# Expert-gate stage: three bfloat16 products per token become one float32 product, and the gate scaling moves from GpSimd and VectorE to ScalarE

## The chip, the cores and the metric

The kernel runs on one NeuronCore of one Trainium2 chip. The metric is the device time of one execution in microseconds (us). Engines are named as in the profile: PE is TensorE (matmul) and PEld its weight loads, DVE is VectorE, ACT is ScalarE, POOL is GpSimd, SP issues most DMAs.

## What is computed

The program is one inference step of a two-layer decoder trunk over 264 tokens (256 of a prompt, 8 of a sample group). Each layer has a mixer (three branches, not touched here) and a product-key expert layer. Of that layer only this matters:

```
sc, ci = top_k(s1 + s2, 16)              # per token: 8 heads x 16 experts = 128 picks
e1 = i1[ci // 16];  e2 = i2[ci % 16]     # expert number = e1 * 128 + e2, both 0..127
gate = softmax(sc)
pre = x . down[e1 * 128 + e2]            # per pick
act = gelu(pre) * gate
out = sum over picks of act * up[e1 * 128 + e2]
```

The kernel does not gather. It computes `gelu(pre)` of all 16384 experts for all tokens and multiplies by a dense gate matrix, which is zero where an expert was not picked. For one token that matrix is G[e1, e2] = sum over the 128 picks of onehot(e1) * gate * onehot(e2): a product with the 128 picks as the contracted dimension, 128 columns of weights (e1) and e2 as the moving columns.

## The kernel before

All engines run their own hand-written instruction streams and meet at counting semaphores (`need`, `wait_ge`, `then_inc`). For each layer `l`, after the mixer, the expert layer runs in this order on PE:

- `down`: 128 steps n (one value of e2 each), 24 products of 264 columns each, in single-pass float32r (`DHL` holds a high and a low part, made by ACT and POOL). ACT takes the result through `gelu` into `ACTS[p = e1, n = e2, token]`. `ACTS` holds `HALF` = 64 values of e2, so the layer is done in two halves `hf`.
- the gate stage for half `hf`: `NB` = 33 blocks of `TB` = 8 tokens, four blocks in flight (`GB` = 4 buffers, PSUM banks 4 to 7).
- `up`: 32 groups g of two values of e2, 48 products of 264 columns each. In half 0 the `down` steps of half 1 are woven in between them.

So there are four gate stages: half 0 and half 1 of layers 0 and 1. Half 0 follows directly on the last `down` steps; half 1 follows on the last `down` steps that are woven into half 0's `up` loop.

For one block of 8 tokens in the gate stage before:

- DVE (`one_hot`) makes `OHE` (one-hot of e2, 64 x 8, bfloat16), `OH1` (one-hot of e1, 128 x 8, bfloat16) and the first of three gate-scaled copies, `OH2[:, b, 0]` = `OHE` times `GP[:, 0]`.
- POOL (its own `one_hot`) makes `OH2[:, b, 1]` and `OH2[:, b, 2]` with `GP[:, 1]` and `GP[:, 2]`.
- PE (`gates`) does 3 bfloat16 products for each token, 24 for a block, each 128 weight columns by 64 moving columns, accumulated into PSUM in the order (token, e2).
- DVE (`gated`) multiplies `ACTS` by the PSUM result. It reads `ACTS` in the order (token, e2), in which neighbours lie 264 elements apart.

`GP` is the gate split into three bfloat16 parts that add up to the float32 value. DVE makes it once for each layer from the transposed picks in PSUM (lines 1482 to 1494, five dependent steps for each of three token groups), and signals `et_evac`. POOL waits for `et_evac` before its first `one_hot`.

DVE keeps four blocks of one-hots ahead: `one_hot` for blocks 0 to 3, then `gated(n)` and `one_hot(n + 4)` in turn. In half 1 it starts as soon as its last `gather` before it is done, while PE is still in the last two `down` steps. The first `gated` waits for `gelu_done`. After the last `gated`, ACT's `up_hi` starts the `up` stage (`need("g_evac", ...)`).

ACT has nothing to do inside the gate stage before. In its program order the last `gelu` of the `down` steps stands ahead of that `need`.

All small operations go through helpers, so the profile shows them under the helper's line: L393 is `mm` on PE, L1100 `tt` on DVE, L821 `f` on ACT, L1601 the POOL `tensor_tensor` of `one_hot`, L1576 POOL's `down_lo`. `OH` in the profile stands for `OH1` and `OH2`.

Of the kernel before, what the change touches and what calls it, by code (L numbers as in the profile page):

```python
# [18 lines left out]
F32 = mybir.dt.float32  # L19
U32 = mybir.dt.uint32  # L20
BF16 = mybir.dt.bfloat16
# [83 lines left out]
def build(nc, d):  # L105
    ctx = ExitStack()
    with ctx:
        def sb(name, *shape, dt=F32):
            return ctx.enter_context(nc.sbuf_tensor(name, list(shape), dt))
# [107 lines left out]
        FR = mybir.dt.float32r  # L217
        ACTS = sb("ACTS", P, HALF, T)
        ET = sb("ET", P, 2, T, dt=BF16)
        GP = sb("GP", P, 3, T, dt=BF16)  # L220
        HHL = sb("HHL", P, 2, KD, T, dt=FR)
        DHL = sb("DHL", P, 2, 2, D_MODEL, dt=FR)
        topk_memory = ExitStack()
# [2 lines left out]
        topk_memory.close()  # L226

        gate_memory = ExitStack()
        OH1 = gate_memory.enter_context(nc.sbuf_tensor("OH1", [P, GB, NK, TB], BF16))
        OHE = gate_memory.enter_context(nc.sbuf_tensor("OHE", [P, GB, HALF, TB], BF16))  # L230
        OH2 = gate_memory.enter_context(nc.sbuf_tensor("OH2", [P, GB, 3, HALF, TB], BF16))
        IOTA = gate_memory.enter_context(nc.sbuf_tensor("IOTA", [P, NK, TB], BF16))
        gate_memory.close()
        UHL = sb("UHL", P, 2, 2, GRP, D_MODEL, dt=FR)
# [23 lines left out]
        PKR = qt[:, 0:2 * NK].rearrange("p (a b) -> p a b", a=2)  # L258
        SE1, SE2, SGA = (qt[:, 2 * NK + n * TOPK:2 * NK + (n + 1) * TOPK] for n in range(3))
        KEYS = ring[:, 4:6].rearrange("p s k m -> p (s k) m")  # L260
        RES = qt[:, 2 * NK + 3 * TOPK:2 * NK + 3 * TOPK + T]
        RAWD, RAWU = 6, 0

        names = """par_in smalls_in lb_in lb_exp mix_sq mix_ss mix_std h_ready shift_out z_mm z_evac xv_mm
# [126 lines left out]
        def _(pe):  # L391
            def mm(out, lhsT, rhs, start=True, stop=True):
                return pe.matmul(out, lhsT, rhs, start=start, stop=stop)  # L393
# [26 lines left out]
            for l in range(DEPTH):  # L420
# [344 lines left out]
                def gates(n, b, turn):  # L765

                    pe.wait_ge(S["g_evac"], turn + (n + 1))
                    pe.wait_ge(S["oh1_ready"], turn + (n + 1))
                    pe.wait_ge(S["oh_ready"], turn + (n + 1))
                    for t in range(TB):  # L770
                        for q in range(3):
                            ins = mm(bank[4 + b][:, t * HALF:(t + 1) * HALF], OH1[:, b, :, t],
                                     OH2[:, b, q, :, t], q == 0, q == 2)
                    ins.then_inc(S["g_mm"], 1)

                need("hlo_done", l + 1)
# [39 lines left out]
        def _(act):  # L816
# [13 lines left out]
            for l in range(DEPTH):  # L830
# [169 lines left out]
                def down_hi(n, b, slot, turn, on):  # L1000

                    act.wait_ge(dn_in[slot], (on + 1) * 16)
                    act.wait_ge(S["pre_mm"], turn + (l * NK + n + 1))
                    f(DHL[:, b, 0], ring[:, RAWD + slot].rearrange("p k e -> p (k e)"), ACT.Copy)\
                        .then_inc(S["dhi_done"], 1)
# [24 lines left out]
                for n in range(HALF - 8, HALF):  # L1030
                    if n == HALF - 8:

                        for tc in range(3):
                            need("sm_in", l * 3 + tc + 1)
                            ga = EG[tc][2] if tc < 2 else SGA[0:64]
                            f(ga, ga, ACT.Exp).then_inc(S["sm_exp"], 1)
                    if n == HALF - 6:

                        need("gs_done", l + 1)
                        for k, src in enumerate((SE1, SE2, SGA)):  # L1040
                            act.dma_start(EG[2][k][0:DEC].rearrange("p a b -> p (a b)"), src[0:64])\
                                .then_inc(S["packed_in"], 16)
                    gelu(n, n % 2, 0, 8, 0)
                    if n + 2 < HALF:
                        down_hi(n + 2, n % 2, (n + 2) % 4, 0, n4 + (n + 2) // 4)
                for hf in range(2):

                    need("g_evac", GB + (l * 2 + hf + 1) * NB)

                    def group(g, b, turn, i, more=True):  # L1050

                        down0 = HALF + 2 * g
                        if hf == 0:
                            for c in range(2):
                                down_hi(down0 + c, c, (2 * b + c) % 4, turn * 2, i + (n4 + (down0 + c) // 4))
                        if more:
                            up_hi(hf * NGRP + g + 1, 1 - b, turn, g + 1, i + (l * NGRP + hf * (NGRP // 2) + (g + 1) // 2))
                        if hf == 0:

                            act.wait_ge(S["alo_done"], turn + (l * 2 * NGRP + g + 3))  # L1060
                            for c in range(2):
                                gelu(down0 + c, c, i, 4, HALF)

                    up_hi(hf * NGRP, 0, 0, 0, l * NGRP + hf * (NGRP // 2))
                    with act.Fori(0, NGRP // 2 - 1) as i:
                        for b in range(2):
                            group(b, b, i * 2, i)
                    group(NGRP - 2, 0, 0, 0)
                    group(NGRP - 1, 1, 0, 0, False)
# [12 lines left out]
        def _(dve):  # L1082
# [5 lines left out]
            def step(ins):  # L1088

                steps[0] += 1  # L1090
                ins.then_inc(S["dve_step"], 1)
                dve.wait_ge(S["dve_step"], steps[0])
# [50 lines left out]
            for l in range(DEPTH):  # L1143
# [338 lines left out]
                for tc in range(3):  # L1482
                    m = P if tc < 2 else DEC
                    tcc = slice(tc * P, tc * P + m)
                    for k in range(2):
                        dve.tensor_copy(ET[:, k, tcc], bank[2 + tc][:, k * P:k * P + m])

                    gate = bank[2 + tc][:, 2 * P:2 * P + m]
                    step(dve.tensor_copy(GP[:, 0, tcc], gate))
                    step(tt(RES[:, tcc], gate, GP[:, 0, tcc], ALU.subtract))  # L1490
                    step(dve.tensor_copy(GP[:, 1, tcc], RES[:, tcc]))
                    step(tt(RES[:, tcc], RES[:, tcc], GP[:, 1, tcc], ALU.subtract))
                    ins = dve.tensor_copy(GP[:, 2, tcc], RES[:, tcc])
                done(ins, "et_evac", l + 1)
                for hf in range(2):
                    step(dve.tensor_copy(IOTA[:], over(cp("iota"), TB)))
# [2 lines left out]
                    def one_hot(n, b, turn):  # L1499

                        tok = bass.ds(turn * TB + n * TB, TB)
                        tt(OHE[:, b], rows(ET[:, 1, tok], HALF), IOTA[:, hf * HALF:(hf + 1) * HALF], ALU.is_equal)\
                            .then_inc(S["oe_ready"], 1)
                        tt(OH1[:, b], rows(ET[:, 0, tok], NK), IOTA[:], ALU.is_equal)
                        dve.wait_ge(S["oe_ready"], turn + (nb + n + 1))
                        tt(OH2[:, b, 0], OHE[:, b], rows(GP[:, 0, tok], HALF), ALU.mult).then_inc(S["oh1_ready"], 1)

                    def gated(n, b, turn):

                        dve.wait_ge(S["g_mm"], turn + (nb + n + 1 + GB))  # L1510
                        a = ACTS[:, :, bass.ds(turn * TB + n * TB, TB)].rearrange("p e t -> p t e")
                        tt(a, a, bank[4 + b][:, :].rearrange("p (t e) -> p t e", t=TB), ALU.mult)\
                            .then_inc(S["g_evac"], 1)

                    for n in range(GB):
# [44 lines left out]
        def _(pool):  # L1560
# [4 lines left out]
            for l in range(DEPTH):  # L1565
# [23 lines left out]
                for hf in range(2):  # L1589
                    if hf:  # L1590

                        pool.wait_ge(S["out_mm"], 2 * KD + (l * 2 + 1) * NGRP * KD)
                    nb = (l * 2 + hf) * NB

                    def one_hot(n, b, turn):

                        pool.wait_ge(S["g_mm"], turn + (nb + n + 1))
                        pool.wait_ge(S["oe_ready"], turn + (nb + n + 1))
                        for q in range(1, 3):
                            gate = rows(GP[:, q, bass.ds(turn * TB + n * TB, TB)], HALF)  # L1600
                            ins = pool.tensor_tensor(OH2[:, b, q], OHE[:, b], gate, ALU.mult)  # L1601
                        ins.then_inc(S["oh_ready"], 1)

                    with pool.Fori(0, NB // GB) as i:
                        for b in range(GB):
                            one_hot(b, b, i * GB)
                    one_hot(NB - 1, 0, 0)

                    def group(g, b, turn, more=True):
                        if hf == 0:  # L1610
                            for c in range(2):
                                down_lo(HALF + 2 * g + c, c, (2 * b + c) % 4, turn * 2)
                        if more:
                            up_lo(hf * NGRP + g + 1, 1 - b, turn)

                    up_lo(hf * NGRP, 0, 0)
                    with pool.Fori(0, NGRP // 2 - 1) as i:
                        for b in range(2):
                            group(b, b, i * 2)
                    group(NGRP - 2, 0, 0)  # L1620
                    group(NGRP - 1, 1, 0, False)
# [96 lines left out]
```

## Time and profile before

| what | us |
|---|---|
| median of 3 runs | 3499.61 (3493.25 to 3500.62) |
| the profiled execution, its own time | 3497.93 |
| span of its instructions | 3496.1 |
| PE busy | 3143.6 (90%) |
| PEld busy | 2866.0 (82%) |
| DVE busy | 2299.9 (66%) |
| POOL busy | 1364.9 (39%) |
| ACT busy | 903.8 (26%) |

A busy time is the sum over the whole span, across stages with different limits. What one stage is limited by has to be read inside that stage. A granted clock of 1.00 means that TensorE runs at 2.4 GHz, 0.50 that it runs at 1.2 GHz.

### The profile page before, as it was taken

What the parts mean: (1) busy time and instruction counts of PE and PEld (TensorE: products, weight loads), DVE (VectorE), ACT (ScalarE), POOL (GpSimd) and SP (SyncE); (2) the same over time, 40 slices, a digit from 0 to 9 for tenths busy, and PEclk for the clock granted to TensorE, in tenths of its full rate; (3) what the DMA queues carried; (4) which work ended last, traced back from release to release, by engine and by line L of the source; (5) the groups of instructions that cost most, each with busy time, mean ns of one, the idle gap of its engine ahead of it and who ended that gap; (6) DMA issues with size and microseconds to landing.
All of it is one profiled execution on the core that took longest, in us unless ns stands there. A gap on an engine that the chain in (4) does not pass through costs nothing.

```text
span 3496.1 us, 60625 instructions
## 1 busy us (share of the span) xinstructions
PE 3143.6 (90%) x22666; PEld 2866.0 (82%) x22666; DVE 2299.9 (66%) x3681; ACT 903.8 (26%) x1196; POOL 1364.9 (39%) x680
## 2 busy tenths in 40 slices
PE   7898669899999999989988886798899899999898
PEld 5676557689989999989967765577899899999897
DVE  1724753169896777988826257521898867779887
ACT  1211210034303444113302112100442044440232
POOL 0000010048776676753300001000687667677432
PEclk9996778999859999769999877599997599996799
DMA  4221301335405555114452122032453055550243
GB/s 176 84 74 53 109 27 61 145 111 170 153 0 165 184 175 180 40 56 162 142 182 73 61 77 85 28 121 85 140 173 120 32 171 177 179 174 12 86 166 120
DMA packets 94598, 395.78 MB, mean 113 GB/s; under 512 B 15074, under 2 KB 16610, under 8 KB 76964
## 3 DMA queue, kind: packets, MB, share of 16 engines
q1 hardware_dynamic: 86692, 379.21, 32.2%
q10 hardware_dynamic: 7808, 15.21, 1.4%
q8 instruction: 68, 1.11, 0.1%
q14 instruction: 30, 0.25, 0.0%
HBM read 385.47 MB, written 8.53 MB: 113 GB/s over the span
## 4 chain that ended last, share of the span: by engine, by line
PE 44%; issue 25%; DVE 19%; POOL 8%; ACT 1%; DVEq 1%; DMA 0%; ACTq 0%; POOLq 0%; SPq 0%
PE bank L393 44%; POOL DHL L1576 7%; DVE arena L1100 5%; DVE OH L1100 4%; DVE ACTS L1100 4%; DVE OHE L1100 2%; POOL arena L1572 1%; ACT arena L821 1%; DVE AHL L1100 1%; DVE xT L1100 1%; DVE UHL L1100 1%; DVEq L1100 1%; DVE arena L1200 0%; DMA arena<-arena 0%; DVE hT L1108 0%
## 5 line engine op out<-in xcount | busy, mean ns | idle before, releaser
L1576 POOL TENSOR_TENSOR DHL<-ring,DHL 128x1024 fp32r<-128x1024 f32 x256 | 633.8, 2491 | 852.3 <-ACT DHL L821 852.3
L393 PE MATMUL bank<-AHL,UHL 128*128 128x264 f32 x6144 | 781.8, 287 | 52.7 <-DVE AHL L1100 37.9
L393 PEld LDWEIGHTS bank<-AHL,UHL 128*128 128x128 f32 x6144 | 764.1, 190 | 64.6 <-issue 38.9
L393 PE MATMUL bank<-HHL,DHL 128*128 128x264 f32 x6144 | 773.1, 286 | 24.6 <-ACT DHL L821 13.7
L393 PEld LDWEIGHTS bank<-HHL,DHL 128*128 128x128 f32 x6144 | 759.0, 189 | 32.3 <-issue 16.4
L393 PE MATMUL bank<-hT,ring 128*128 128x264 f32 (+1 forms) x2496 | 591.7, 395 | 26.0 <-issue 13.2
L393 PEld LDWEIGHTS bank<-hT,ring 128*128 128x128 f32 x2496 | 472.8, 192 | 134.9 <-issue 33.7
L1100 DVE TENSOR_TENSOR xT<-xT,bank 128x264 f32<-128x264 f32 x1040 | 411.7, 424 | 248.3 <-PE bank L393 243.6
L1582 POOL TENSOR_TENSOR UHL<-ring,UHL 128x1024 fp32r<-128x1024 f32 x128 | 367.9, 2875 | 274.0 <-ACT UHL L821 274.0
L821 ACT ACTIVATE UHL<-ring 128x2048 fp32r<-128x2048 f32 x128 | 244.5, 1910 | 667.4 <-DVE ACTS L1100 419.8
L393 PE MATMUL bank<-OH 128*128 128x64 bf16 x3168 | 402.2, 302 | 15.1 <-POOL OH L1601 9.7
L393 PEld LDWEIGHTS bank<-OH 128*128 128x128 bf16 x3168 | 377.6, 146 | 39.2 <-issue 36.1
L1100 DVE TENSOR_TENSOR arena<-arena 128x128 f32<-128x128 f32 (+5 forms) x408 | 272.8, 711 | 204.3 <-ACT arena L821 152.7
L393 PE MATMUL bank<-arena 64*64 64x64 f32 (+7 forms) x3392 | 295.0, 275 | 119.5 <-DVE arena L1100 106.0
L393 PEld LDWEIGHTS bank<-arena 64*64 64x64 f32 (+3 forms) x3392 | 264.3, 182 | 159.3 <-DVE arena L1100 107.9
L1572 POOL TENSOR_TENSOR arena<-arena 128x512 f32<-128x512 f32 x28 | 38.7, 1383 | 886.5 <-DVE arena L1100 886.5
L1601 POOL TENSOR_TENSOR OH<-OHE,GP 128x512 bf16<-128x512 bf16 x264 | 327.1, 1258 | 91.8 <-DVE OHE L1100 90.3
L1100 DVE TENSOR_TENSOR UHL<-ring,UHL 128x1024 fp32r<-128x1024 f32 x128 | 277.6, 2168 | 102.5 <-ACT AHL L821 102.5
L821 ACT ACTIVATE arena<-bank 128x264 f32<-128x264 f32 (+6 forms) x228 | 101.4, 454 | 768.7 <-PE bank L393 709.0
L821 ACT ACTIVATE DHL<-ring 128x1024 fp32r<-128x1024 f32 x256 | 262.9, 1052 | 13.8 <-DMA ring<-down 9.3
L821 ACT ACTIVATE ACTS<-bank 128x264 f32 (+1 forms) x256 | 100.4, 392 | 621.3 <-PE bank L393 621.1
L1100 DVE TENSOR_TENSOR AHL<-ACTS,AHL 128x528 fp32r<-128x528 f32 x128 | 229.8, 1795 | 0.0
(120 smaller groups left out, 1989.8 us busy)
## 6 DMA issues: line engine op xcount, KB each, us to landing
ring<-down SPq DMA_DIRECT2D x256, 512.0 KB, 3.5
ring<-up SPq DMA_DIRECT2D x128, 1024.0 KB, 4.7
ring<-wm SPq DMA_DIRECT2D x100, 1024.0 KB, 4.9
arena<-hs ACTq DMA_DIRECT2D x2, 1280.0 KB, 7.8
o_hs<-arena ACTq DMA_DIRECT2D x2, 1280.0 KB, 4.5
arena<-cm SPq DMA_DIRECT2D x2, 1160.0 KB
arena<-rs ACTq DMA_DIRECT2D x2, 1024.0 KB, 7.8
o_rs<-arena ACTq DMA_DIRECT2D x2, 1024.0 KB, 7.1
```

Source lines behind the costliest of these rows:

```text
L393: return pe.matmul(out, lhsT, rhs, start=start, stop=stop)
L821: return act.activation(out, in_, fn, **kw)
L1100: return dve.tensor_tensor(out, a, b, op)
L1572: pool.tensor_tensor(AT_[:, c], AT_[:, c], (T5, VS)[c], ALU.add).then_inc(S["at_add"], 1)
L1576: pool.tensor_tensor(DHL[:, b, 1], ring[:, RAWD + slot].rearrange("p k e -> p (k e)"), DHL[:, b, 0].bitcast(F32), ALU.subtract).then_inc(S ...
L1582: pool.tensor_tensor(UHL[:, b, 1, 1], ring[:, RAWU + 2 * b + 1].rearrange("p k m -> p (k m)"), UHL[:, b, 0, 1].bitcast(F32), ALU.subtract) ...
L1601: ins = pool.tensor_tensor(OH2[:, b, q], OHE[:, b], gate, ALU.mult)
```

## The change

- For each token one product in native float32 replaces three in bfloat16. The trace shows a native float32 product as two weight loads and two matmuls, so a block goes from 24 of each to 16 of each.
- `OH1` becomes float32, laid out (token, e1). DVE makes it from `EF[:, 0]`, the float32 copy of e1, and the constant row of numbers.
- `OH2` (three bfloat16 copies) goes; `OHG` (one float32 copy, laid out (token, e2)) comes. ACT makes it: for each token one ACTIVATE with function Copy of `OHE[:, b, :, t]` (64 elements, 8 apart) whose scale is the per-partition column `EF[:, 1, tok]`, the gate. That is 8 ACTIVATEs for a block, 264 for a stage, written out without a loop. They stand in ACT's stream behind the last `gelu` and ahead of `need("g_evac", ...)`.
- POOL's `one_hot` goes, DVE's third operation in `one_hot` goes, and so does the split of the gate into `GP`; DVE copies e1 and gate to `EF` instead, with no steps that wait for each other.
- PE writes each token's 64 results 8 elements apart, so that PSUM lies in the order (e2, token). `gated` then reads `ACTS` and PSUM in that order, in runs of 8 tokens.
- `oh_ready`, which PE waits for, is now signalled by ACT; `oh1_ready` still by DVE, now after `OH1`.

```diff
@@ tensor, gates
-                        for q in range(3):
-                            ins = mm(bank[4 + b][:, t * HALF:(t + 1) * HALF], OH1[:, b, :, t],
-                                     OH2[:, b, q, :, t], q == 0, q == 2)
+                        ins = mm(bank[4 + b][:, :].rearrange("p (e t) -> p e t", t=TB)[:, :, t], OH1[:, b, t, :],
+                                 OHG[:, b, t, :])
@@ scalar, behind the last gelu of the down steps
+                need("et_evac", l + 1)
                 for hf in range(2):
+                    nb = (l * 2 + hf) * NB
+                    for n in range(NB):
+                        b = n % GB
+                        need("oe_ready", nb + n + 1)
+                        need("g_mm", nb + n + 1)
+                        for t in range(TB):
+                            tok = slice(n * TB + t, n * TB + t + 1)
+                            ins = f(OHG[:, b, t, :], OHE[:, b, :, t], ACT.Copy, scale=EF[:, 1, tok])
+                        ins.then_inc(S["oh_ready"], 1)
 
                     need("g_evac", GB + (l * 2 + hf + 1) * NB)
@@ vector, once a layer
-                    for k in range(2):
-                        dve.tensor_copy(ET[:, k, tcc], bank[2 + tc][:, k * P:k * P + m])
-
-                    gate = bank[2 + tc][:, 2 * P:2 * P + m]
-                    step(dve.tensor_copy(GP[:, 0, tcc], gate))
-                    step(tt(RES[:, tcc], gate, GP[:, 0, tcc], ALU.subtract))
-                    step(dve.tensor_copy(GP[:, 1, tcc], RES[:, tcc]))
-                    step(tt(RES[:, tcc], RES[:, tcc], GP[:, 1, tcc], ALU.subtract))
-                    ins = dve.tensor_copy(GP[:, 2, tcc], RES[:, tcc])
+                    dve.tensor_copy(ET[:, 1, tcc], bank[2 + tc][:, P:P + m])
+                    dve.tensor_copy(EF[:, 0, tcc], bank[2 + tc][:, 0:m])
+                    ins = dve.tensor_copy(EF[:, 1, tcc], bank[2 + tc][:, 2 * P:2 * P + m])
@@ vector, one_hot and gated
-                        tt(OH1[:, b], rows(ET[:, 0, tok], NK), IOTA[:], ALU.is_equal)
-                        dve.wait_ge(S["oe_ready"], turn + (nb + n + 1))
-                        tt(OH2[:, b, 0], OHE[:, b], rows(GP[:, 0, tok], HALF), ALU.mult).then_inc(S["oh1_ready"], 1)
+                        tt(OH1[:, b], over(EF[:, 0, tok], NK), rows(cp("iota"), TB), ALU.is_equal)\
+                            .then_inc(S["oh1_ready"], 1)
...
-                        a = ACTS[:, :, bass.ds(turn * TB + n * TB, TB)].rearrange("p e t -> p t e")
-                        tt(a, a, bank[4 + b][:, :].rearrange("p (t e) -> p t e", t=TB), ALU.mult)\
+                        a = ACTS[:, :, bass.ds(turn * TB + n * TB, TB)]
+                        tt(a, a, bank[4 + b][:, :].rearrange("p (e t) -> p e t", t=TB), ALU.mult)\
                             .then_inc(S["g_evac"], 1)
@@ gpsimd: one_hot and its loop are removed
```

## Rows read from the trace of the kernel before

**Rows 1.** Stretches inside two gate stages: window, us, busy time (instructions) by engine, clock, DMA.

```profile
943.50:1045.00 101.50, 98.43 (x778) 92.08 (x775) 100.78 (x125) 0.00 (x0) 77.84 (x63) 0.50 0.00 0
1435.00:1533.60 98.60, 96.31 (x763) 90.75 (x760) 97.65 (x122) 0.00 (x0) 75.22 (x61) 0.50 0.00 0
```

**Rows 2.** Timeline, one block: start, us, engine, line, tiles, shape, count [idle before].

```profile
956.67 0.41 DVE L1100 TENSOR_TENSOR OHE<-ET,IOTA 128x512 bf16<-128x512 bf16 x1
957.01 0.68 DVE L1100 TENSOR_TENSOR OH<-ET,IOTA 128x1024 bf16<-128x1024 bf16 x1
957.61 1.26 DVE L1100 TENSOR_TENSOR OH<-OHE,GP 128x512 bf16<-128x512 bf16 x1
958.79 1.13 DVE L1100 TENSOR_TENSOR ACTS<-ACTS,bank 128x512 f32 x1
...
957.32 2.45 POOL L1601 TENSOR_TENSOR OH<-OHE,GP 128x512 bf16<-128x512 bf16 x2 [0.71 <-DVE OHE L1100]
...
956.72 2.85 PEld L393 LDWEIGHTS bank<-OH 128*128 128x128 bf16 x24 [0.32 <-issue]
```

**Rows 3.** Native float32 products elsewhere: timeline, group by shape, and windows with their clock.

```profile
496.18 13.73 PEld L393 LDWEIGHTS bank<-arena 128*128 128x128 f32 x64 [3.76 <-DVE arena L1100]
...
496.00:509.50 13.50, 13.32 (x63) 13.32 (x63) 0.12 (x1) 0.00 (x0) 0.00 (x0) 0.50 0.00 1
...
L393 PE MATMUL bank<-arena 128*128 128x64 f32 x64 | 20.8, 429 | 0.0
...
257.00:317.00 60.00, 44.22 (x263) 36.56 (x264) 12.44 (x18) 4.60 (x10) 0.00 (x0) 0.50 0.04 10
...
719.90:723.00 3.10, 3.09 (x27) 3.10 (x28) 0.00 (x0) 1.25 (x3) 0.00 (x0) 1.00 0.00 0
```

**Rows 4.** Windows at the entry of two gate stages, columns as in the first group.

```profile
939.00:941.50 2.50, 0.06 (x1) 0.02 (x1) 2.50 (x3) 0.39 (x1) 2.36 (x2) 1.00 0.39 156
941.50:943.50 2.00, 1.99 (x17) 2.00 (x18) 2.00 (x4) 0.00 (x0) 1.62 (x2) 1.00 0.00 0
...
1425.30:1431.30 6.00, 6.00 (x51) 5.95 (x50) 5.74 (x8) 0.39 (x1) 4.04 (x4) 1.00 0.00 0
1431.30:1435.00 3.70, 3.70 (x33) 3.70 (x33) 3.70 (x5) 0.40 (x1) 3.18 (x4) 1.00 0.02 4
```

**Rows 5.** ACT operations: groups by shape (busy us, mean ns), and two in a row.

```profile
L821 ACT ACTIVATE arena<-bank 128x264 f32<-128x264 f32 x112 | 43.1, 391 | 380.2 <-PE bank L393 379.8
L821 ACT ACTIVATE arena<-bank,PAR 128x264 f32<-128x264 f32 x24 | 10.1, 483 | 1.0 <-PE bank L393 1.0
L821 ACT ACTIVATE topk<-topk 128x128 f32<-128x128 f32 x4 | 1.0, 302 | 0.0
...
L821 ACT ACTIVATE DHL<-ring 128x1024 fp32r<-128x1024 f32 x256 | 262.9, 1052 | 13.8 <-DMA ring<-down 9.3 <-issue 2.9
...
1048.71 1.99 ACT L821 ACTIVATE DHL<-ring 128x1024 fp32r<-128x1024 f32 x2
```

**Rows 6.** DVE operations in float32, groups by shape.

```profile
L1100 DVE TENSOR_TENSOR arena<-bank,arena 128x512 f32<-128x512 f32 x72 | 48.6, 688 | 41.3 <-PE bank L393 41.3
L1100 DVE TENSOR_TENSOR arena<-arena 128x1024 f32<-128x1024 f32 x18 | 21.9, 1224 | 0.5
```

**Rows 7.** Timeline at the edges of two gate stages: last gelu, last product's reader.

```profile
939.09 0.39 ACT L821 ACTIVATE ACTS<-bank 128x264 f32<-128x264 f32 x1 [2.53 <-PE bank L393]
...
1045.25 1.07 DVE L1100 TENSOR_TENSOR ACTS<-ACTS,bank 128x512 f32<-128x512 f32 x1 [0.97 <-PE bank L393]
...
1431.36 0.40 ACT L821 ACTIVATE ACTS<-bank 128x264 f32<-128x264 f32 x1 [2.47 <-PE bank L393]
...
1533.63 1.07 DVE L1100 TENSOR_TENSOR ACTS<-ACTS,bank 128x512 f32<-128x512 f32 x1 [0.98 <-PE bank L393]
```

**Rows 8.** Timeline, the gate's split ahead of the first stage.

```profile
931.73 2.45 POOL L1576 TENSOR_TENSOR DHL<-ring,DHL 128x1024 fp32r<-128x1024 f32 x1 [1.66 <-ACT DHL L821]
931.96 2.37 DVE L1100 TENSOR_TENSOR topk<-topk,GP 128x128 f32<-128x128 f32 x1
```

More of the change, by code:

```diff
@@ L219, in build @@
         ET = sb("ET", P, 2, T, dt=BF16)
-        GP = sb("GP", P, 3, T, dt=BF16)
+        EF = sb("EF", P, 2, T)
         HHL = sb("HHL", P, 2, KD, T, dt=FR)
@@ L228, in build @@
         gate_memory = ExitStack()
-        OH1 = gate_memory.enter_context(nc.sbuf_tensor("OH1", [P, GB, NK, TB], BF16))
+        OH1 = gate_memory.enter_context(nc.sbuf_tensor("OH1", [P, GB, TB, NK], F32))
         OHE = gate_memory.enter_context(nc.sbuf_tensor("OHE", [P, GB, HALF, TB], BF16))
-        OH2 = gate_memory.enter_context(nc.sbuf_tensor("OH2", [P, GB, 3, HALF, TB], BF16))
+        OHG = gate_memory.enter_context(nc.sbuf_tensor("OHG", [P, GB, TB, HALF], F32))
         IOTA = gate_memory.enter_context(nc.sbuf_tensor("IOTA", [P, NK, TB], BF16))
@@ L260, in build @@
         KEYS = ring[:, 4:6].rearrange("p s k m -> p (s k) m")
-        RES = qt[:, 2 * NK + 3 * TOPK:2 * NK + 3 * TOPK + T]
         RAWD, RAWU = 6, 0
@@ L1593, in _ @@
                     nb = (l * 2 + hf) * NB
[L1595 to L1607, printed above, removed]
                     def group(g, b, turn, more=True):
```

## The prediction

> **What bounds the kernel now.** The page's busy shares are averages over unlike stages, so I read the stage itself. The table of windows inside two gate stages [rows 1] shows DVE busy 100.78 of 101.5 us and 97.65 of 98.6 us. PE looks nearly as busy (98.43 and 96.31), but the timeline of one block [rows 2] tells them apart: DVE's four operations start at 956.67, 957.01, 957.61 and 958.79, each some 0.08 us before the one ahead of it ends. With the same overlap for the fourth (1.13) that is 0.34 + 0.60 + 1.18 + 1.05 = 3.17 us with no pause. PE loads its 24 weights in 2.85 us and then stands 0.32 us; POOL works 2.45 us and stands 0.71 us, until DVE's OHE comes. So DVE sets a pace of 3.17 us for a block, PE has 0.3 us to spare, and 33 blocks are 104.6 us. Measured from first product to last: 941.5 to 1045.2 is 103.7 us in half 0 [rows 4, 7], 1431.3 to 1533.6 is 102.3 us in half 1. There are four such stages, 412 us of the execution's 3497.9.
>
> Second, TensorE's clock. Both stages run at 0.50 (1.2 GHz) [rows 1]; each enters at 1.00 and falls 2 to 4 us later [rows 4]. The bfloat16 products don't feel it: in half 1 PE shows 33 in 3.70 us at 1.00 (those already running counted) [rows 4], and it loads for 24 in 2.85 us at 0.50 [rows 2]: 0.11 to 0.12 us each, either way.
>
> **DVE's block.** OHE stays at 0.34. OH1 becomes float32: 1024 elements take 1224 ns [rows 6], against 0.68 now; less the overlap of 0.08, 1.14 on the path. The scaled copy (1.18) goes. `gated` loses its long stride: 512 float32 elements from PSUM take 688 ns [rows 6] against 1.13 now, 0.61 on the path; the runs of 8 may keep some of the stride's price, so between 0.61 and 1.05. Sum 0.34 + 1.14 + 0.61 = 2.1 us (at most 2.5), down from 3.17.
>
> **ACT's block.** One scaling reads 64 elements. From 302 ns for 128 and 1052 for 1024 [rows 5] an element costs 0.84 ns, so 64 cost 248; a per-partition operand adds 483 - 391 = 92 [rows 5]: 340 ns. Two in a row take 1.99 us where one takes 1052 ns [rows 5], so the second starts about 0.1 us before the first's end: 0.24 us each. Eight last 7 x 0.24 + 0.34 = 2.0 us. Bounds: 1.25 us without the operand's price, 2.7 without overlap. No row shows ACT reading every eighth bfloat16 element; I take it as free, and price the contrary below.
>
> **PE's block, the term that decides.** A native float32 product is two weight loads and two matmuls: 32 products of this very shape, 128x128 by 64 columns, stand in the page as x64 [rows 3]. So a block has 16 pairs. What is one worth? With one moving column at clock 0.50, 64 weight loads take 13.73 us, about 0.213 us each (the last one's 0.1 us of tail left out), though there is nothing to stream [rows 3]: the load of 128 float32 columns is the limit. At 1.00, with 128 moving columns, 28 start in 3.10 us, 0.112 us [rows 3]. Hence 16 pairs are 3.41 us at 0.50 and 1.79 us at 1.00. The first is above today's 3.17, the second far below: the new products feel the clock that the old ones ignored.
>
> I take 0.50. The gate's entry gets worse. ACT's scalings stand behind the last `gelu`, which ends at 939.48 and 1431.76 [rows 7]. So the first product waits until about 0.1 us after eight scalings: 941.6 and 1433.9. In half 0 PE pauses 2.5 us, as it does today [rows 4], and today the clock falls 2 us after such a pause. In half 1 PE today runs on without any [rows 4]; a pause of 2.6 us is new. Once at 0.50 a stretch of native float32 products, PE busy 44.2 of 60 us, stayed there throughout [rows 3], and the products of [rows 1] did for 100 us.
>
> At 0.50 PE is the last to be ready: 3.41 against DVE 2.1 and ACT 2.0, with four buffers; a block's way back (gated, OHE, scaling) is some 3.2 us, and three other blocks of 3.41 cover it. No cover is left for PE: a pause of 0.1 us for each block (from 0; the 0.32 us of today is DVE's) would cost 132 x 0.1 = 13 us.
>
> The Trainium skill ("TensorE: Matmul & The Clock Gate", LDWEIGHTS) gives a weight load as its columns divided by 1.2 GHz, 107 ns for 128. The 0.213 us of [rows 3] disagrees for float32 at 0.50, and the row is what I take. By the rule a block would cost PE 1.7 us, and the case would be the second rival below.
>
> **The sum.** PE's products in a stage: 33 x 3.41 = 112.6 us, 0.3 for the last one's tail, less 1.0 for what is done at 1.00 before the fall (0 to 2.0, after [rows 4]) = 111.9.
> - Half 0: start +0.1, products 111.9 - 103.7 = +8.2, the last `gated` 0.69 instead of 1.07 [rows 7] = -0.4 (0 if the runs cost as the stride did). Sum +7.9.
> - Half 1: start 1433.9 instead of 1431.3 = +2.6, products 111.9 - 102.3 = +9.6, last `gated` -0.4. Sum +11.8.
> - The gate's split goes, 15 dependent steps for a layer. It ends before PE's last `down` step does, and ACT's wait behind the last `gelu` now sets the start: nothing gained. DVE's earlier float32 one-hots meet POOL's `down_lo` there, as a 2.37 us step does that waits out a POOL operation [rows 8]; if POOL is the one delayed, PE's last steps lose 0 to 2 us for a layer. I take 0.
> - POOL's scalings go: POOL is then idle, and nothing waits for it. ACT stood idle there; no queue or DMA issue stands behind its scalings but the `up` stage's first split, which waits for the last `gated` anyway. SP's queue isn't passed.
>
> Two layers: 2 x (7.9 + 11.8) = +39.4, so 3497.9 + 39.4 = 3537.3 for an execution like the profiled one. The runs' median lies 1.7 higher; I say 3538. The forecast's own bounds: head at 1.00 -4 to +4, ACT's start -3 to +3, PE's pauses 0 to +13, POOL 0 to +4, `gated` 0 to +1.6: 3530 to 3560.
>
> **Rivals.**
> 1. *A stage keeps 1.00.* Then PE's 1.79 is hidden and DVE's 2.1 to 2.3 (say 2.2) sets the pace: 33 x 2.2 + 1.8 for the first block = 74.4 us, 37.5 less than the forecast's 111.9. One such stage of four gives 3500, two 3463, all four 3388. It decides at the entry. For it: native float32 products with no pause run at 1.00 [rows 3], and so do half 1's first 33 products [rows 4]. Against it: the pause that ACT's place in the order makes before each stage.
> 2. *The load for 64 moving columns is shorter than for 1*, below 3.17 / 16 = 0.198 us at 0.50. At about 0.11 us DVE's pace rules whatever the clock: also 3388. Against it: the row with one column [rows 3], where nothing but the load is left.
> 3. *Results 8 elements apart slow the matmul.* At 0.50 a pass of 64 columns has its load's 0.213 us to hide in, so it must become more than that long to matter. Doubled pairs would be 0.43 us, 6.8 us a block: 113 us more for a stage, 3990. No row has a strided result. The Trainium skill ("PSUM — Partial Sum Buffer", Specifications) says that any non-contiguous pattern slows matmuls significantly; no run so far shows by how much.
> 4. *ACT's strided reads.* From 3.41 / 8 = 0.43 us a scaling ACT sets the pace; at 0.5 us a block is 4.0: 33 x 0.59 = +19 for a stage, 3616.
>
> That the change doesn't make one product of three would show as 24 pairs a block, and I see no way to it.
>
> **How the numbers follow.** The forecast 0.77; one stage at 1.00 0.05; two or more, or rival 2, 0.12; rivals 3 and 4 0.06. A measurement of this kernel tells about 0.2% (7 us) from no change: 3492.6 to 3506.6. Faster: 0.12. Same: 0.04 of the one-stage case. Slower: 0.77 + 0.06 + 0.01 = 0.84. The forecast's own range holds a little less than 8 in 10, so the range goes down to the one-stage case: 3498 to 3560.
>
> **What would show it.** Right: weight loads on `OH` tiles 0.213 us apart at clock 0.50 with no pauses, DVE and ACT with gaps in the gate stage, first products 2.5 us behind the last `gelu`'s start in every stage, stages of about 112 us. Wrong: a clock of 1.00 inside a stage, a pair below 0.2 us at 0.50, scalings above 0.3 us apart, or matmul pairs much longer than the load.

## The result: slower by 1.3%, with PE as the bound

| kernel | median of the runs, us | ratio to the kernel before |
|---|---|---|
| before | 3496.43 (3490.78 to 3500.62) | |
| after | 3540.27 (3539.65 to 3545.87) | 1.0129 [1.0115, 1.0143] |

The change costs 43.8 us; 39.4 were predicted (3538 us, range 3498 to 3560). The 4.4 us between the two are less than the kernel before differs from run to run (3490.78 to 3500.62). The profiled execution is the longest of the four (3545.87), so what follows is read inside the stages.

Windows of the kernel after: the pause ahead of the first gate stage, its start, and the inside of two stages. Columns: window, its length, busy time (instructions) of PE, PEld, DVE, ACT and POOL, granted clock, DMA share, GB/s.

```profile
932.80:935.80 3.00, 0.06 (x2) 0.07 (x1) 1.62 (x3) 2.94 (x10) 0.00 (x0) 1.00 0.47 172
935.80:939.00 3.20, 3.20 (x17) 3.20 (x17) 0.00 (x0) 3.20 (x12) 0.00 (x0) 0.53 0.00 0
950.00:1048.00 98.00, 98.00 (x462) 98.00 (x461) 57.75 (x81) 64.83 (x208) 0.00 (x0) 0.50 0.00 0
...
1441.00:1549.00 108.00, 108.00 (x508) 108.00 (x507) 63.92 (x89) 75.04 (x243) 0.00 (x0) 0.50 0.00 0
```

Against [rows 1], DVE's share falls from 99% to 59%, PE is busy without a gap, and the clock is the same 0.50 (1.2 GHz). 98 us hold 462 matmuls: 0.212 us each.

The timeline of one block says the same (start, length, engine, line, tiles, shape, count, idle time before):

```profile
999.88 4.60 PEld L392 LDWEIGHTS bank<-OHG,OH 128*128 128x128 f32 x21
...
1000.76 0.69 DVE L1108 TENSOR_TENSOR ACTS<-ACTS,bank 128x512 f32 x1 [1.26 <-PE bank L392]
1001.37 0.42 DVE L1108 TENSOR_TENSOR OHE<-ET,IOTA 128x512 bf16<-128x512 bf16 x1
1001.70 1.22 DVE L1108 TENSOR_TENSOR OH<-EF,CP 128x1024 f32<-128x1024 f32 x1
1001.82 2.49 ACT L819 ACTIVATE OHG<-OHE,EF 128x64 f32<-128x64 bf16 x8 [0.92 <-DVE OHE L1108]
1004.17 0.69 DVE L1108 TENSOR_TENSOR ACTS<-ACTS,bank 128x512 f32 x1 [1.25 <-PE bank L392]
```

From one `gated` to the next is 1004.17 - 1000.76 = 3.41 us, against 3.17 in [rows 2]. DVE's three operations start 0.61 and 0.33 us apart and the last takes 1.22: 2.16 us, then it waits 1.25 us for PE. ACT works 2.49 us and waits 0.92.

The edges of layer 0's two stages, the same columns: the last `gelu`, the first scalings, the first product, the last `gated`.

```profile
932.86 0.39 ACT L819 ACTIVATE ACTS<-bank 128x264 f32<-128x264 f32 x1 [2.90 <-PE bank L392]
933.15 3.66 ACT L819 ACTIVATE OHG<-OHE,EF 128x64 f32<-128x64 bf16 x12
935.76 1.07 PE L392 MATMUL bank<-OHG,OH 128*128 128x64 f32 x5 [2.94 <-ACT OHG L819]
...
1048.44 0.69 DVE L1108 TENSOR_TENSOR ACTS<-ACTS,bank 128x512 f32<-128x512 f32 x1 [2.73 <-PE bank L392]
...
1434.18 0.39 ACT L819 ACTIVATE ACTS<-bank 128x264 f32<-128x264 f32 x1 [2.47 <-PE bank L392]
...
1437.08 0.74 PE L392 MATMUL bank<-OHG,OH 128*128 128x64 f32 x5 [2.94 <-ACT OHG L819]
...
1549.37 0.69 DVE L1108 TENSOR_TENSOR ACTS<-ACTS,bank 128x512 f32<-128x512 f32 x1 [2.73 <-PE bank L392]
```

The last `gelu` and the last `gated` of layer 1's two stages, before (L821, L1100) and after (L819, L1108):

```profile
2670.83 0.39 ACT L821 ACTIVATE ACTS<-bank 128x264 f32<-128x264 f32 x1 [2.53 <-PE bank L393]
2777.11 1.07 DVE L1100 TENSOR_TENSOR ACTS<-ACTS,bank 128x512 f32<-128x512 f32 x1 [1.01 <-PE bank L393]
3162.64 0.39 ACT L821 ACTIVATE ACTS<-bank 128x264 f32<-128x264 f32 x1 [2.47 <-PE bank L393]
3264.88 1.07 DVE L1100 TENSOR_TENSOR ACTS<-ACTS,bank 128x512 f32<-128x512 f32 x1 [0.99 <-PE bank L393]
```

```profile
2696.80 0.39 ACT L819 ACTIVATE ACTS<-bank 128x264 f32<-128x264 f32 x1 [2.91 <-PE bank L392]
2811.70 0.69 DVE L1108 TENSOR_TENSOR ACTS<-ACTS,bank 128x512 f32<-128x512 f32 x1 [2.72 <-PE bank L392]
3198.07 0.39 ACT L819 ACTIVATE ACTS<-bank 128x264 f32<-128x264 f32 x1 [2.47 <-PE bank L392]
3312.84 0.69 DVE L1108 TENSOR_TENSOR ACTS<-ACTS,bank 128x512 f32<-128x512 f32 x1 [2.73 <-PE bank L392]
```

From the start of the last `gelu` to the end of the last `gated`, in us, with [rows 7] for layer 0 before:

| stage | before | after | difference | predicted |
|---|---|---|---|---|
| layer 0, half 0 | 107.23 | 116.27 | +9.0 | +7.9 |
| layer 0, half 1 | 103.34 | 115.88 | +12.5 | +11.8 |
| layer 1, half 0 | 107.35 | 115.59 | +8.2 | +7.9 |
| layer 1, half 1 | 103.31 | 115.46 | +12.1 | +11.8 |

The four make +42.0 of the 43.8. Outside them single executions differ both ways: up to the last `gelu` of the first stage 932.9 us against 939.1 before, from layer 0's last `gated` to the last `gelu` ahead of layer 1's first stage 1146.7 against 1136.1. The runs below in which ACT scales give 934.0 to 945.3 and 1136.0 to 1141.0 for these two stretches.

### The profile page after: what moved, and what is told of

Its sections match the earlier page's. It is cut to its first block, busy times and chain, and to the rows that moved or that the text cites. A ratio compares the mean times of both kernels' runs of the same rounds, so it can differ in the third digit from the quotient of the medians.

```text
span 3544.1 us, 58589 instructions
## 1 busy us (share of the span) xinstructions
PE 3189.9 (90%) x21610; PEld 2934.9 (83%) x21610; DVE 2156.8 (61%) x3525; ACT 1229.6 (35%) x2252; POOL 1040.1 (29%) x416
## 4 chain that ended last, share of the span: by engine, by line
PE 55%; issue 24%; DVE 9%; POOL 9%; ACT 2%; DMA 0%; ACTq 0%; DVEq 0%; POOLq 0%; SPq 0%
PE bank L392 55%; POOL DHL L1577 8%; DVE arena L1108 5%; POOL arena L1573 1%; ACT arena L819 1%; DVE AHL L1108 1%; DVE UHL L1108 1%; DVE xT L1108 1%; DVE arena L1208 0%; DMA arena<-arena 0%; DVE hT L1116 0%; ACT L819 0%; DVE arena L1281 0%; DVE arena L1288 0%; ACT OHG L819 0%
## 5 line engine op out<-in xcount | busy, mean ns | idle before, releaser
L1108 DVE TENSOR_TENSOR xT<-xT,bank 128x264 f32<-128x264 f32 x1040 | 411.7, 424 | 252.2 <-PE bank L392 247.5
L392 PE MATMUL bank<-OHG,OH 128*128 128x64 f32 x2112 | 448.6, 419 | 11.8 <-ACT OHG L819 11.7
L392 PEld LDWEIGHTS bank<-OHG,OH 128*128 128x128 f32 x2112 | 447.8, 331 | 12.7 <-issue 12.7
L1108 DVE TENSOR_TENSOR arena<-arena 128x128 f32<-128x128 f32 (+5 forms) x408 | 272.7, 711 | 206.8 <-ACT arena L819 155.0
L819 ACT ACTIVATE arena<-bank 128x264 f32<-128x264 f32 (+6 forms) x228 | 101.4, 454 | 762.9 <-PE bank L392 703.9
L819 ACT ACTIVATE OHG<-OHE,EF 128x64 f32<-128x64 bf16 x1056 | 326.3, 395 | 92.7 <-DVE OHE L1108 92.6
L819 ACT ACTIVATE UHL<-ring 128x2048 fp32r<-128x2048 f32 x128 | 244.4, 1909 | 291.1 <-PE bank L392 247.8
L1108 DVE TENSOR_TENSOR UHL<-ring,UHL 128x1024 fp32r<-128x1024 f32 x128 | 278.2, 2174 | 99.5 <-ACT AHL L819 99.5
L819 ACT ACTIVATE ACTS<-bank 128x264 f32 (+1 forms) x256 | 100.4, 392 | 628.8 <-PE bank L392 628.7
L819 ACT ACTIVATE DHL<-ring 128x1024 fp32r<-128x1024 f32 x256 | 262.9, 1052 | 11.6 <-DMA ring<-down 9.8
L1108 DVE TENSOR_TENSOR AHL<-ACTS,AHL 128x528 fp32r<-128x528 f32 x128 | 229.7, 1794 | 0.0
```

Source lines behind the costliest of these rows:

```text
L819: return act.activation(out, in_, fn, **kw)
L1108: return dve.tensor_tensor(out, a, b, op)
```

## The experiments

All start from the kernel after unless said otherwise; each ratio is to the kernel before, run on the same chip.

### What limits a pair: 32 columns instead of 64

```diff
-  mm(bank[4 + b][...][:, :, t], OH1[:, b, t, :], OHG[:, b, t, :])
+  mm(bank[4 + b][...][:, 0:HALF // 2, t], OH1[:, b, t, :], OHG[:, b, t, 0:HALF // 2])
```

> The kernel after with 32 instead of 64 moving columns in each gate product: half of the gate matrix is not computed. My theory: at 0.50 the weight load of 128 float32 columns is the limit of a pair, as the products with one moving column (0.213 us) had it, so the pairs stay 0.213 us apart, a block 3.41 us, the stage 112 us, and the time 3540 within 3 us. If streaming the columns were the limit, a pair would halve to 0.11 us, ACT's 2.45 us would set the pace, and the time would fall by some 116 us to 3424.

One execution took 3543.79 us, 0.8 us outside the 3 that I allowed and within the kernel after's own 3539.65 to 3545.87. A window inside the first stage, and PE's row of a timeline:

```profile
950.00:1048.00 98.00, 98.00 (x461) 98.00 (x461) 58.19 (x81) 65.96 (x213) 0.00 (x0) 0.50 0.00 0
...
999.90 4.67 PE L392 MATMUL bank<-OHG,OH 128*128 128x32 f32 x21
```

Half the columns, and the same count in 98 us: 461 against 462. At 0.50 the weight load is the limit, not the streaming.

### Does the load's price belong to the native product? Single-pass float32

Results side by side, as in the next run, and:

```diff
-  OH1 ... F32      OHG ... F32
+  OH1 ... FR       OHG ... FR
```

> The kernel after with both one-hots as single-pass float32 (one weight load and one matmul for a product instead of two), results side by side in PSUM and the last multiplication strided as in the kernel before. The gates are rounded to the single-pass format, so part of their accuracy is left out. A block has 8 pairs instead of 16. At 0.213 us each it costs PE 1.7 us, at 0.11 us 0.9: at either clock PE is no longer the bound. ACT's eight scalings (2.39 us) or DVE's three (0.34 + 1.14 + 1.05 = 2.5 us) are: 33 x 2.5 + 1.5 = 84 us a stage instead of 112, -112 us, 3428. The distance of the pairs inside a block at 0.50 tells whether the 0.213 us belongs to a load of 128 float32 columns or to the native product's pass. If the stage stays at 112 us, the two passes are not what bounds it.

One execution took 3421.63 us. Timeline of one block, and a window of the first stage:

```profile
1003.38 1.78 PEld L392 LDWEIGHTS bank<-OHG,OH 128*128 128x128 f32 x8 [0.62 <-issue]
1003.41 1.89 PE L392 MATMUL bank<-OHG,OH 128*128 128x64 f32 x8 [0.52 <-ACT OHG L819]
...
950.00:1026.00 76.00, 59.50 (x253) 56.26 (x253) 74.65 (x90) 74.86 (x250) 0.00 (x0) 0.50 0.00 0
```

Eight pairs, one matmul lasting 0.40: (1.89 - 0.40) / 7 = 0.213 us from one to the next. In both formats, then, a load of 128 float32 columns has this price at 0.50. With 8 loads a block PE waits for ACT, and the stage lasts 33 x 2.39 us = 79 us with the clock still at 0.50. So the change's loss is the number of float32 loads times their price at this clock. The same kernel, timed:

> The kernel with single-pass products again, timed against the kernel before; the gates are rounded to the single-pass format, so part of their accuracy is left out. One look gave 3421.6 us, with all four stages at clock 0.50 and 78.7 us long, as long as those of the run with unread products at 1.00 (3408.8). If the stage's length is all that decides, the two lie 0.2% to 0.5% apart, the time 3410 to 3425 and the ratio 0.974 to 0.979. If what follows the stage at 0.50 (the up stage's first 14 us) costs more than the 0.35 us that its start shows, it is above 3430.

3405.0 us (3401.91 to 3409.51), ratio 0.9743 [0.9727, 0.976]: a little below my 3410 to 3425, and faster than both kernels, though with gates rounded to the single-pass format. What follows the stage at 0.50 costs nothing that shows.

### Results 8 apart in PSUM

```diff
-  mm(bank[4 + b][:, :].rearrange("p (e t) -> p e t", t=TB)[:, :, t], ...)
+  mm(bank[4 + b][:, t * HALF:(t + 1) * HALF], ...)
```

`gated` reads both operands as in the kernel before.

> The kernel after with the products' results side by side in PSUM, as the kernel before has them, and the last multiplication reading both operands with that stride again; nothing is left out. My theory: results 8 elements apart cost the float32 products nothing, since their pairs are 0.213 us apart at 0.50 and 0.112 us at 1.00 either way, and DVE has over 1 us to spare in a block of 3.41: the stages stay at 112 us, the time within 3 us of 3540. If the strided results cost PE anything, the pairs come closer together than 0.213 us and a stage shrinks by 33 x 16 times the difference: 5 us a stage for 10 ns.

One execution took 3547.16 us, 7 above my 3540. A window in the first stage, and `gated`:

```profile
960.00:1058.00 98.00, 98.00 (x461) 97.97 (x460) 69.35 (x81) 65.54 (x210) 0.00 (x0) 0.50 0.00 0
...
1003.69 1.10 DVE L1108 TENSOR_TENSOR ACTS<-ACTS,bank 128x512 f32 x1 [0.84 <-PE bank L392]
```

The same 461 matmuls in 98 us; only `gated` goes back from 0.69 to 1.10 us, in DVE's spare time but for the last one of a stage. The stages are 2.3 us longer in all; the first one's last `gelu` starts at 943.4 us instead of 932.9, which is outside what was changed. The third rival falls: the stride costs PE nothing at 0.50.

### What sets the clock: pause, rest inside the blocks, or both

Three runs separate them. **Only the pause filled:**

```diff
+  need("et_evac", l + 1)
+  need("out_evac", ...)
+  for j in range(26):
+      mm(bank[2][:, 0:T], HHL[:, 0, j % KD, 0:P], HHL[:, 0, j % KD, :])
   with pe.Fori(0, NB // GB) as i:   # the stage's loop
```

> The kernel after, and 26 products whose result nobody reads (264 columns, 0.12 us each at clock 1.00) that PE makes in its pause of 2.9 us ahead of each gate stage. Nothing of the computation is left out. My theory says that PE's products at 0.213 us a pair are the bound because the clock is 0.50, and that the pause ahead of the stage only fixes when the clock falls. If the pause is what brings the clock down, a filled pause lets the stage stay at 1.00, PE needs 1.79 us a block and ACT's eight scalings (2.45 us) set the pace: 33 x 2.45 + 2 = 83 us a stage instead of 112, four stages -116 us, near 3424. If the native float32 products themselves bring it down, as they did in the kernel before's half 1 with no pause, the stage starts a few us longer at 1.00 and then falls: -1 to -2 us a stage, 3532 to 3540.

3534.43 us (3532.8 to 3536.67), ratio 1.0091 [1.0065, 1.0116]. Windows of the filled pause, the stage's first 5 us, and the rest; then the start of half 1:

```profile
937.20:940.20 3.00, 3.00 (x27) 2.99 (x26) 1.55 (x3) 3.00 (x11) 0.00 (x0) 1.00 0.43 164
940.20:945.20 5.00, 4.17 (x36) 3.96 (x36) 2.74 (x4) 5.00 (x18) 0.00 (x0) 1.00 0.00 0
945.20:1050.00 104.80, 104.80 (x494) 104.80 (x493) 61.93 (x87) 73.75 (x239) 0.00 (x0) 0.50 0.00 0
...
1439.40:1447.00 7.60, 6.34 (x54) 6.01 (x53) 5.03 (x8) 7.60 (x27) 0.00 (x0) 1.00 0.01 3
```

With no pause half 0 runs 5 us at 1.00 and half 1 (the last row) 7.6, while ACT is busy without a gap and PE rests between the blocks (4.17 us busy of 5.00); then the clock falls all the same.

**Only the blocks filled** (with the two `need` lines of the run before):

```diff
   for t in range(TB): ins = mm(bank[4 + b]..., OH1..., OHG...)
   ins.then_inc(S["g_mm"], 1)
+  for j in range(4):
+      mm(bank[2][:, 0:T], HHL[:, 0, j, 0:P], HHL[:, 0, j, :])
```

> The kernel after with the 4 unread products of 264 columns behind each block's 16 pairs, but without the 26 that fill the pause of 2.9 us ahead of the stage. Nothing is left out. It tells whether the pause or the stage itself sets the clock. My theory: the clock falls 0.3 to 3 us into the stage, as in the kernel after, because of the pause; then at 0.50 a block costs PE 16 x 0.213 + 4 x 0.22 = 4.29 us with no rest at all. If the clock doesn't come back under such work, a stage is 33 x 4.29 = 141 us, 29 more than the kernel after's 112, and the time 3655. If it comes back soon, as PE never rests, the stage is near the 78.7 us of the run with both, and the time 3410 to 3440.

3657.67 us (3650.5 to 3670.44), ratio 1.0465 [1.0436, 1.0495]. The first stage as one window:

```profile
938.10:1079.00 140.90, 140.90 (x657) 140.90 (x657) 64.67 (x90) 79.09 (x256) 0.00 (x0) 0.50 0.00 0
```

The clock was 0.50 from the first product behind the pause on and did not come back in 141 us in which PE never rested: 33 x 4.27 us.

**Both:**

> As the run that fills the pause, and in addition 4 more unread products of 264 columns behind each block's 16 pairs in all four stages. Nothing is left out. More work for PE, so if the clock has nothing to do with what PE does it can only be slower: at 0.50 a block is 16 x 0.213 + 4 x 0.22 = 4.29 us, 33 of them 142 us, +30 a stage, 3660. If a PE that rests less holds 1.00, a block costs PE 16 x 0.112 + 4 x 0.12 = 2.27 us, below ACT's 2.45: 33 x 2.45 + 2 = 83 us a stage, -29 each, 3424, which is below the kernel before's 3496.

3408.82 us (3406.59 to 3410.11), ratio 0.9733 [0.9708, 0.9757]: faster than both kernels too, with more work for PE. The first stage, and two rows of a block:

```profile
939.20:1017.90 78.70, 78.70 (x659) 76.36 (x658) 64.66 (x90) 76.58 (x256) 0.00 (x0) 1.00 0.00 0
...
979.90 1.86 PEld L392 LDWEIGHTS bank<-OHG,OH 128*128 128x128 f32 x16
981.68 0.54 PEld L392 LDWEIGHTS bank<-HHL 128*128 128x128 f32 x4
```

All of the stage at 1.00: 16 loads in 1.86 us, 0.11 each, and ACT (76.58 of 78.70 us) paces a block of 2.385 us.

### Whose scaling: POOL instead of ACT

One POOL operation for a block, ACT's 264 scalings gone:

```diff
+  pool.tensor_tensor(OHG[:, b], OHE[:, b].rearrange("p e t -> p t e"),
+                     over(EF[:, 1, bass.ds(turn * TB + n * TB, TB)], HALF), ALU.mult)
```

> The kernel after, with the gate scaling taken from ACT and done by one POOL operation for each block (512 elements). Nothing is left out. My theory: the eight scalings behind ACT's last gelu are what PE waits 2.94 us for ahead of each stage, and inside a stage PE is the bound whoever scales. So the first product moves up by 2.5 to 2.9 us in each stage, the block stays 3.41 us (POOL needs 1.3 to 2.5 us, hidden), and the time falls by 10 to 12 us to 3528 to 3531. If POOL then delays DVE's one-hots through the port they share, the gain at the start is lost: 3540. If the clock stayed at 1.00 for want of a pause, a stage would be bound by DVE or POOL at 2.3 to 2.5 us, 83 us instead of 112, and the time 3420.

3508.32 us (3503.12 to 3511.34), ratio 1.0019 [1.0005, 1.0034]: 20 us better than my theory. The first product of half 1, and two windows of the first stage:

```profile
1430.68 3.57 PE L392 MATMUL bank<-OHG,OH 128*128 128x64 f32 x31
1430.88 0.39 ACT L819 ACTIVATE ACTS<-bank 128x264 f32<-128x264 f32 x1 [2.48 <-PE bank L392]
...
939.00:949.80 10.80, 9.41 (x82) 9.08 (x81) 10.80 (x12) 0.00 (x0) 9.36 (x5) 1.00 0.09 37
949.80:1045.00 95.20, 95.20 (x448) 95.13 (x447) 61.57 (x82) 0.00 (x0) 54.72 (x27) 0.50 0.00 0
```

The start is gained as expected: half 1's first product lies ahead of the last `gelu`, not 2.90 us behind it. What I had missed is the head: 10.8 us at 1.00 hold 82 matmuls that would take 82 x 0.213 = 17.5 us at 0.50. That is up to 6.7 us a stage.

With the 4 unread products as well (the pause isn't filled, as there is hardly one):

> POOL scales the second one-hot, one operation for a block, as in the run of that kind, and PE makes 4 unread products of 264 columns behind each block's 16 pairs; the pause ahead of the stage is not filled, because without ACT's scalings there is hardly any. Nothing is left out. My theory: the clock stays at 1.00 through all four stages, because it did so with the same 4 products where ACT scaled. A block then costs PE 16 x 0.112 + 4 x 0.122 = 2.28 us, above POOL's 2.03 and DVE's 2.1: 33 x 2.28 + 0.3 = 75.5 us a stage, 3.2 less than the 78.7 of that run, and the start 2.9 us earlier: 4 x 6.1 = -24, 3384. The rival is that POOL's and DVE's share of a port makes a block as long as ACT's (2.39 us): only the start is gained, -12, 3397. If the clock falls, PE's block is 4.3 us and the time 3640.

3413.2 us (3406.68 to 3429.03), ratio 0.9761 [0.972, 0.9802]. My 3384 was wrong; the rival had the slower block right, but its 3397 was too low as well. Groups inside a stage (count, busy us, mean ns, idle before), and the stage:

```profile
L1594 POOL TENSOR_TENSOR OHG<-OHE,EF 128x512 f32<-128x512 bf16 x28 | 57.1, 2038 | 14.7 <-DVE OHE L1102 14.1 <-PE bank L392 0.5
L1102 DVE TENSOR_TENSOR OHE<-ET,IOTA 128x512 bf16<-128x512 bf16 x28 | 25.3, 905 | 0.0
...
938.00:1020.00 82.00, 80.58 (x657) 75.93 (x658) 80.56 (x93) 0.10 (x1) 64.84 (x32) 1.00 0.02 6
```

Beside POOL, DVE's `OHE` takes 0.905 us instead of 0.42, and DVE (80.56 of 82.00) paces a block of 2.48 us, longer than ACT's 2.385. The start is gained, the stage loses as much.

With 2 unread products instead of 4:

> As the run in which POOL scales and PE makes 4 unread products a block, with 2 of them instead of 4. If the clock stays at 1.00, PE needs 16 x 0.112 + 2 x 0.122 = 2.04 us a block, and DVE or POOL set the pace at 2.1 us as in the first 10 us of a stage where POOL scaled and PE made none: 33 x 2.1 = 69.5 us, 6 less than with 4 unread products, 3360. If two are too few to hold it, the clock falls some 10 us into the stage as it did with none, a block is 16 x 0.213 + 2 x 0.22 = 3.85 us, and the time about 4 x 15 us above the 3508 of the run with none: 3565.

Its executions took 3415 to 3497 us, with granted clocks of 0.893 to 0.928, so its ratio (0.9821 [0.9758, 0.9884]) is that of a mixture. The profiled one, the longest of the four (3497.38), shows both outcomes, first half 0, then half 1 of layer 0:

```profile
937.30:969.10 31.80, 29.20 (x238) 27.41 (x239) 31.80 (x36) 0.15 (x1) 26.04 (x14) 1.00 0.04 15
969.10:1045.00 75.90, 75.90 (x357) 75.90 (x356) 43.73 (x58) 0.00 (x0) 38.41 (x19) 0.50 0.00 0
1430.10:1512.10 82.00, 73.71 (x595) 68.44 (x594) 80.55 (x94) 0.39 (x1) 63.77 (x32) 1.00 0.00 0
```

Half 0 fell after 32 us, half 1 held 1.00 to its end, under the same work and with PE busy only 73.71 of 82.00 us. Both stages of layer 1 fell, after 17 and 24 us.

### Why ACT's scaling was mis-sized: 64 elements in a row

From the run with pause and blocks filled:

```diff
-  OHE [P, GB, HALF, TB]      f(OHG[:, b, t, :], OHE[:, b, :, t], ...)
+  OHE [P, GB, TB, HALF]      f(OHG[:, b, t, :], OHE[:, b, t, :], ...)
-  tt(OHE[:, b], rows(...), ...)
+  tt(OHE[:, b].rearrange("p t e -> p e t"), rows(...), ...)
```

> The run with the filled pause and 4 unread products a block, with OHE laid token after token, so that ACT's scalings read 64 elements in a row instead of every eighth, and DVE writes OHE with that stride. Nothing is left out. I had put a scaling at 340 ns and 0.24 us from the next; it took 392 and 0.30. If the stride of its source is the reason, a scaling now takes about 340 ns, eight in a row 2.0 instead of 2.49 us, PE's 16 x 0.112 + 4 x 0.122 = 2.27 us becomes the pace of a block instead of ACT's 2.39, and each stage loses 33 x 0.11 = 3.6 us and 0.45 of its pause: 4 x 4 = -16, 3393. If a scaling of 64 elements takes 392 ns however it reads, nothing changes: 3409, or more where DVE's strided OHE exceeds its 0.42 us by over 0.3.

3631.88 us (3627.1 to 3638.07), ratio 1.0375 [1.0358, 1.0392], far above my 3393. ACT's group in the kernel after (count: duration min/median/max in ns, first and last start) and then in this run, with a block's rows and the first stage's windows:

```profile
L819 ACT ACTIVATE OHG<-OHE,EF x1056: 388/392/428, 933.1 to 3302.4; 128x64 f32<-128x64 bf16 x176
```

```profile
L825 ACT ACTIVATE OHG<-OHE,EF x1056: 330/332/351, 945.1 to 3392.5; 128x64 f32<-128x64 bf16 x176
...
1000.87 2.02 ACT L825 ACTIVATE OHG<-OHE,EF 128x64 f32<-128x64 bf16 x8 [1.98 <-DVE OHE L1114]
1002.39 2.45 DVE L1114 TENSOR_TENSOR OHE<-ET,IOTA 128x512 bf16<-128x512 bf16 x1
...
947.70:958.90 11.20, 9.53 (x82) 9.13 (x80) 11.20 (x9) 7.33 (x30) 0.00 (x0) 1.00 0.00 0
958.90:1082.00 123.10, 123.05 (x574) 123.08 (x574) 113.13 (x86) 56.46 (x224) 0.00 (x0) 0.50 0.00 0
```

A scaling takes 332 ns and eight last 2.02 us, as predicted from [rows 5]; the stride of the source is the missing 60 ns. But DVE's write of `OHE` goes from 0.42 to 2.45 us, DVE paces the blocks, PE waits for it, and the clock falls 11 us into the stage. At 0.50 the 4 unread products then cost a block 0.86 us (4.27 in the run with only the blocks filled, less 3.41).

## Why the prediction held, step by step

**PE's pair and the bound: right.** 16 pairs of 0.213 us are 3.41 us at 0.50, and 0.112 at 1.00: both from [rows 3], both met (462 in 98 us; 16 loads in 1.86). That one moving column and 64 cost the same was the key step, and 32 columns confirm it. With 64 columns a pair was 0.213 us at 0.50, as with one, so the second rival falls. The Trainium skill ("TensorE: Matmul & The Clock Gate", LDWEIGHTS) puts a load at its columns divided by 1.2 GHz, which makes an estimated 107 ns for 128. For float32 the runs show 0.213 us at 0.50 and 0.112 at 1.00, so that figure is met here at the higher clock only.

**The clock: right in the outcome, incomplete in the reason.** I took 0.50 because of the new pause, and held in the first rival that the entry decides. With the pause filled alone the clock still fell, after 5 to 7.6 us; with the scaling on POOL and hardly a pause, after 11. Filling the blocks alone left it at 0.50. Where ACT scales, filling both held it at 1.00, but no longer in the last run, where PE waits for DVE's slower `OHE`. So the pause that I gave as the reason was enough, but not needed: without it 0.50 would have come some us later. What the stages that fell without a pause have in common is that PE at 1.00 rests in each block, because ACT or DVE is slower than PE's own work. That this rest lets the clock fall is inferred and not shown: an unread product adds 264 columns of work as well as busy time, no run separates the two, and one stage with 2 of them held 1.00 although PE rested. The first rival's price was near: 37.5 us less for a stage, and at 1.00 the stage took 78.7 instead of 112.6 us, 33.9 less. Its pace was ACT's 2.385 us, not DVE's 2.2.

**The head at 1.00: too large for layer 0.** I took 1.0 us off each stage for it. In half 0 of layer 0 the window from 935.8 has 0.53, so almost nothing was won. Less start and end, the products' term is +8.9 and +9.9 in layer 0 instead of +8.2 and +9.6; in layer 1 it is +8.1 and +9.6, as forecast.

**ACT's scaling: mis-sized.** 392 ns and 2.49 us for eight, against 340 and 2.0; "I take it as free", of the read of every eighth bfloat16 element, is the step that failed, as the last run shows. So the first product lies 2.90 us behind the start of the last `gelu`, and the start costs +0.5 and +3.0 us instead of +0.1 and +2.6. At 0.30 to 0.31 us a scaling, on the edge of my own sign of being wrong, ACT stays below the 0.43 of the fourth rival.

The start cost 4 x 0.4 = 1.6 us more than forecast and the products 0.7 + 0.3 - 0.1 = 0.9: together about the 2.6 us by which the stages' 42.0 exceeds 39.4. The other 1.8 of the 43.8 lies outside the stages, where single executions differ by more, and no run explains it. My own sum, 3537.3 + 1.7, is 3539.0 and not the 3538 that I wrote.

**DVE's block: right.** 2.16 us for 2.1, `OH1` 1.22 and `gated` 0.69 as the rows had them; the runs of 8 keep no price of the stride. The last `gated` gives the 0.4 us.

**POOL at half 0's entry: right to be small.** I took 0 from a range of 0 to 2. The timeline of the kernel after, and PE's sequencer's wait ahead of the stage (us in total, times, longest):

```profile
928.05 3.48 POOL L1577 TENSOR_TENSOR DHL<-ring,DHL 128x1024 fp32r<-128x1024 f32 x1 [0.19 <-ACT DHL L819]
...
929.20 2.62 DVE L1108 TENSOR_TENSOR OHE<-ET,IOTA 128x512 bf16<-128x512 bf16 x1
...
PEld bank L392 <- POOL DHL L1577: 0.3, 1, 0.3
```

Side by side both last longer than elsewhere: `down_lo` 3.48 us against 2.45 in [rows 8], `OHE` 2.62 against 0.42. PE loses 0.3 us by it.

**Results 8 apart: right.** The Trainium skill ("PSUM — Partial Sum Buffer", Specifications) says that any non-contiguous pattern slows matmuls significantly. With float32 products of 64 columns no run here shows it, at 0.50 (461 or 462 matmuls in 98 us either way) or at 1.00 (16 strided ones 0.11 us apart in the run with pause and blocks filled, as the plain ones of 128 columns in [rows 3]).

## What to carry to other kernels

Ask first what a product's weight load costs at the clock that the stage really has: fewer products can cost more, where each now loads float32 weights at 0.50. A clock of 0.50 is itself a price that may be taken back: here with unread products in the pause and in every block, or, where the scaling on POOL left hardly a pause, in the blocks alone. With half as many of them it came out differently from stage to stage. The other way is fewer loads: one single-pass product per token did as well at 0.50 as the native ones did at 1.00, but it rounds the gates to that format.

## What the runs showed of the hardware

- A load of 128 float32 columns takes 0.213 us at 0.50, in the native and in the single-pass format; one of 128 bfloat16 columns took 0.12 at the same clock [rows 2].
- After a pause of 2.9 us, native and unread products with no rest stayed at 0.50 for 141 us; the same work with the pause filled stayed at 1.00 for 78.7 us. With 2 unread products a block and the scaling on POOL, one of four stages stayed at 1.00.
- ACT pays about 60 ns more for 64 bfloat16 elements read 8 apart than in a row (392 against 332 ns); DVE's bfloat16 write 64 apart costs six times the plain one (2.45 against 0.42 us).
- DVE's bfloat16 `OHE` took 0.905 us in blocks of 2.48 us beside POOL's scaling, 0.42 without.
